# Two layers of a streaming encoder: the norm's weights multiplied in before 1/rms is known, and 1/rms applied together with the residual add

**Profile.** The page is one execution under the profiler, slowest core; times in us unless marked ns, Lnnn a source line. Parts: engine busy times, 40 slices in busy tenths (PEclk is TensorE's granted clock), DMA queues, the critical chain, the costliest instruction groups (busy, mean ns, idle before and its releaser), DMA issues.

```text
span 1386.2 us, 18759 instructions; the slowest of 8 cores (1377.0 to 1386.2 us)
## 1 busy us (share of the span) xinstructions
PE 1315.9 (95%) x6448; PEld 605.1 (44%) x6448; DVE 598.2 (43%) x842; ACT 512.3 (37%) x766; POOL 217.4 (16%) x492
## 2 busy tenths in 40 slices
PE   3977899999999999999999999999999999999997
PEld 2433444444444444444444444444444444444443
DVE  4877655666554345432354344432354222111122
ACT  4656863777843323222133323222133201111110
POOL 3112211100122112011022112011022002000000
PEclk9998999999999999999999999999999999999999
DMA  9999949654589329935558428935458439953042
GB/s 210 194 170 204 205 120 183 111 100 64 91 214 202 115 106 162 166 68 92 99 141 206 133 104 155 161 69 92 92 152 194 125 106 166 173 89 60 8 114 92
DMA packets 50925, 183.89 MB, mean 133 GB/s; under 512 B 5904, under 2 KB 6032, under 8 KB 50576
## 3 DMA queue, kind: packets, MB, share of 16 engines
q0 software_dynamic: 28368, 102.38, 45.3%
q1 hardware_dynamic: 22320, 80.26, 17.4%
q10 hardware_dynamic: 144, 0.05, 0.0%
HBM read 251.48 MB, written 33.55 MB: 206 GB/s over the span
## 4 chain that ended last, share of the span: by engine, by line
PE 85%; DVE 4%; issue 3%; DMA 3%; ACT 3%; POOL 1%; DVEq 0%; POOLq 0%; ACTq 0%; SPq 0%
PE psum L850 41%; PE psum L915 22%; PE psum L859 11%; PE psum L903 7%; DMA wring<-w_sc 2%; PE psum L883 2%; PE psum L925 2%; DMA WORK<-x 1%; DVE WORKB L1097 1%; DVE psum L1083 1%; POOL STAT L1249 1%; DVE A L1122 0%; POOL wring L1271 0%; DVE WORK L1087 0%; PE psum L893 0%
## 5 line engine op out<-in xcount | busy, mean ns | idle before, releaser
L850 PE MATMUL psum<-XN,wring 128*128 128x512 bf16 x2816 | 638.4, 380 | 8.9 <-DVE A L1103 5.2
L850 PEld LDWEIGHTS psum<-XN,wring 128*128 128x128 bf16 x2816 | 274.5, 98 | 337.6 <-issue 16.8
L915 PE MATMUL psum<-wring,A 128*128 128x512 bf16 x1408 | 307.3, 379 | 0.0
L1103 DVE TENSOR_TENSOR A<-A,psum 128x512 bf16<-128x512 bf16 x176 | 120.2, 685 | 296.0 <-PE psum L850 286.1
L859 PE MATMUL psum<-XN,wring 128*128 128x512 bf16 x896 | 220.3, 394 | 8.5 <-DMA wring<-w_sc 4.5
L963 ACT ACTIVATE A<-psum 128x512 bf16<-128x512 f32 x176 | 105.0, 597 | 324.5 <-PE psum L850 324.2
L1083 DVE SCALAR_TENSOR_TENSOR psum<-psum,STAT,GAIN 128x1024 f32<-128x1024 f32 x64 | 82.7, 1292 | 299.1 <-POOL STAT L1249 299.1
L915 PEld LDWEIGHTS psum<-wring,A 128*128 128x128 bf16 x1408 | 137.1, 98 | 162.1
L944 ACT ACTIVATE WORKB<-psum 128x1024 bf16<-128x1024 f32 x64 | 65.5, 1023 | 334.7 <-PE psum L915 253.8
L859 PEld LDWEIGHTS psum<-XN,wring 128*128 128x128 bf16 x896 | 88.1, 101 | 119.3 <-issue 25.2
L903 PE MATMUL psum<-wring,Y 128*128 128x512 bf16 x512 | 119.7, 388 | 10.7 <-DVE Y L1150 8.4
(11 more groups left out here) (116 smaller groups left out, 613.6 us busy)
## 6 DMA issues: line engine op xcount, KB each, us to landing
wring<-w_gu POOLq DMA_DIRECT2D x88, 512.0 KB, 16.3
hbuf<-WORK SPq DMA_DIRECT2D x48, 512.0 KB, 3.5
WORK<-hbuf SPq DMA_DIRECT2D x48, 512.0 KB, 5.2
wring<-w_dn POOLq DMA_DIRECT2D x44, 512.0 KB, 7.1
WORK<-x SPq DMA_DIRECT2D x32, 512.0 KB, 8.9
wring<-w_outs POOLq DMA_DIRECT2D x20, 512.0 KB, 7.1
wring<-w_sc POOLq DMA_DIRECT2D x12, 768.0 KB, 23.8
out<-WORK SPq DMA_DIRECT2D x16, 512.0 KB, 3.1
```

Source lines behind the costliest of these rows:

```text
L850: ins = e.matmul(ps(s.bank), lhsT=W[:, c, s.up * P:(s.up + 1) * P], rhs=XN[s.half][:, c, toks(s.tile)], start=(c == 0), stop=(c == KC - 1))
L915: ins = e.matmul(ps(it.pair + q), lhsT=A[:, c, blk(it.b)], rhs=W[:, c % 2, q * NT:(q + 1) * NT], start=(c == 0), stop=(c == HC - 1))
L1103: e.tensor_tensor(out=a, in0=a, in1=ps(s.bank), op=ALU.mult).then_inc(sems["up"], 1)
```

**Old kernel.**

| | before |
|---|---|
| time, median of 3 runs | 1384.99 us (1384.36 to 1386.15) |
| the profiled execution's own time | 1387.77 us |
| its span on the slowest core | 1386.2 us |
| spans of the 8 cores | 1377.0 to 1386.2 us |
| TensorE matmuls | 1315.9 us busy, 95% of the span |
| VectorE | 598.2 us, 43% |
| ScalarE | 512.3 us, 37% |
| GpSimd | 217.4 us, 16% |
| TensorE's share of the chain that ended last | 85% |

**Computes.**

```python
def rms_norm(x, g):
    y = x * lax.rsqrt(jnp.mean(x * x, axis=-1, keepdims=True) + RMS_EPS)
    return y * g

def reference(x, ...):
    h = x
    for layer in range(2):
        hn = rms_norm(h, norm_mix_pre[layer])
        m = even_mixer(hn, ...) if layer % 2 == 0 else odd_mixer(hn, ...)  # ends with a projection to 1024 columns
        h = h + rms_norm(m, norm_mix_post[layer])
        f = swiglu(rms_norm(h, norm_ffn_pre[layer]), w_gate[layer], w_up[layer], w_down[layer])
        h = h + rms_norm(f, norm_ffn_post[layer])
    return h
```

**Modification.** In step `post2` VectorE first multiplies the projection in PSUM by the norm's weights, as soon as ScalarE's square of it is done; its second instruction multiplies by 1/rms, a factor of each row, and adds the residual, as one scalar_tensor_tensor. The first instruction becomes a plain tensor_tensor. The number of instructions, the buffers and the other engines' programs stay as they are; the product of three factors is formed in another order.

```diff
                 elif k == "post2":
                     it = s.it
                     dve.wait_ge(f"c_gain{it.post}", loaded_gains[it.post])
+                    dve.wait_ge("ssq", it.sq1)
+                    e.tensor_tensor(out=pair(it.pair), in0=pair(it.pair), in1=GAIN[:, it.post, :],
+                                    op=ALU.mult).then_inc(sems["mn"], 1)
+                    dve.wait_ge("mn", it.mv)
                     dve.wait_ge("rstd", it.rs1)
-                    e.scalar_tensor_tensor(out=pair(it.pair), in0=pair(it.pair), scalar=STAT[:, it.st1, 2:3],
-                                           in1=GAIN[:, it.post, :], op0=ALU.mult, op1=ALU.mult).then_inc(sems["mn"], 1)
-                    dve.wait_ge("mn", it.mv)
                     dve.wait_ge(it.loaded[0], it.loaded[1])
-                    e.tensor_tensor(out=hst(it.slot), in0=hst(it.slot), in1=pair(it.pair),
-                                    op=ALU.add).then_inc(sems["hres"], 1)
+                    e.scalar_tensor_tensor(out=hst(it.slot), in0=pair(it.pair), scalar=STAT[:, it.st1, 2:3],
+                                           in1=hst(it.slot), op0=ALU.mult, op1=ALU.add).then_inc(sems["hres"], 1)
```

**Outcome.** The edit saved 0.67% of the run time.

| | before | after |
|---|---|---|
| time, median of 4 executions each | 1385.12 us (1384.36 to 1386.15) | 1375.99 us (1375.18 to 1376.04) |
| ratio after/before | | 0.9933, 95% interval 0.9920 to 0.9947 |
| span of the profiled execution, slowest core | 1386.2 us | 1374.5 us |
| spans of the 8 cores, median | 1380.5 us | 1370.1 us |

The kernel became 9.1 us faster, about twice what was forecast. The median of after counts all four of its executions, one of them disturbed on one die (1621.7 us); its range, the ratio and all medians further on leave such executions out.

What follows compares the result with a forecast made beforehand. TensorE was taken as the bound, busy 95% of the span and carrying 85% of the last-ending chain. Gains 1.0 + 3.0 + 0.9 + 0.4 = 5.3 us, less 0.6, gave 1380.3 us, range 1377.3 to 1384.2.

Steps and rivals of the forecast that it cites:

- The saving of each block: Normalisation after a projection: the product needs only the square and runs while GpSimd works, saving about 1.0 us of wait.
- The early stretch: 92 to 135 us, chain through VectorE: three bare normalisations give 3.0 us; a fourth at 208 us gives 0.9.
- The place at 208 us: A fourth normalisation that shows up in the chain at 208 us, priced at 0.9 us.
- In the long dense stretches TensorE hides all of it: Long dense stretches: VectorE's earlier finish gains nothing there, except 0.4 us where one block's wait still holds TensorE.
- one remaining wait: At 527 us one block's wait still holds TensorE for 0.86 us; 0.4 us of gain added for it.
- The end: Last block, bare path: the last add ends and the last store begins about 1.0 us earlier.
- The way to a slower kernel: New forms cost some 0.5 us more or mixer's VectorE work shifts; early gain lost, near 1388 us; slower 0.05.
- steps that then wait for something else: Taken off the summed gain of 5.3 us: 0.6 us for steps that then wait for something else.

**Why the prediction was right on the mechanism and wrong on the size.**

The main cause of the measured gain: VectorE's product by the norm's weights now runs during the 1.15 us in which it used to wait for GpSimd's 1/rms, so that in most of the 64 blocks VectorE is done 0.98 us sooner (4.96 to 3.98 us from the start of the square). With the same two instruction forms but the old wait ahead of the product the kernel took 1386.2 us beside 1386.2 before, ratio 1.0001 (0.9989 to 1.0014): the earlier start is the whole gain.

It counts only where TensorE stands still behind VectorE, and those places lie in 12 of the 64 blocks: among the first 8, and at four later ones. With the earlier start in the first 8 blocks alone the kernel gained 3.6 us (2.2 to 5.0), in four later blocks alone 4.7 us (3.2 to 6.1), in the other 52 alone nothing that shows (ratio 1.0002, 0.9992 to 1.0012). All together the change took the kernel from 1385.1 to 1376.0 us, ratio 0.9933 (0.9920 to 0.9947).

- **The saving of each block, put at about 1.0 us: right.** It measured 0.98. The product takes 1.23 us and the second pass 1.28, as priced from the passes of before (1.22 and 1.29); 1/rms is ready before the product ends.
- **The early stretch, put at 3.9 us: right in the sum, in part by luck.** The forecast had three normalisations between 92 and 135 us (3.0) and one at 208 us (0.9) on the chain that ended last. With the earlier start in the first 8 blocks alone the kernel gained 3.6 us. The place at 208 us gave its 0.9. From block 0 to block 4, where the three lie, that kernel was about 2.0 us shorter than the kernels that left these blocks alone (97.5 us against 99.4 to 99.5), and the changed kernel 3.2 us (96.3), against the 3.0 forecast. Another 1.0 came from a place the forecast didn't name: at 197 us TensorE had waited 1.11 us for the residual add on seven of eight cores, and after the change on none. The traces of before and after, one execution each, had 5.4 between them.
- **"In the long dense stretches TensorE hides all of it", with 0.4 us for one remaining wait: this is the step that failed, and the main miss.** The dense stretches hide it, but at four places between them they don't: at 436, 749, 1061 and 1150 us of the kernel before, each at the last block of a group of eight, TensorE stood still for 1.66, 1.37, 1.37 and 2.00 us behind VectorE. With the earlier start in these four blocks alone the kernel gained 4.7 us; the forecast had put them at nothing. The one wait that it priced (0.86 us at 527 us) gave nothing: it vanished, and the next wait on the same path grew from 0.79 to 1.76, because VectorE there stands waiting for the 1/rms of another block. GpSimd makes that one only at 523.6 us of the changed kernel, behind weight loads that it is busy issuing from 519.3 to 523.5.
- **How the four could have been seen.** The view of waits of the kernel before had both rows: TensorE waiting for the add of the residual, 3.7 us in three waits with one of 2.0, and TensorE waiting for VectorE's gated product of the feed-forward part, which frees a PSUM bank for it, 5.2 us in four waits. The second names a line that the change doesn't touch. But that product stands in VectorE's queue behind the block's two passes, and so three of the waits for it (1.66, 1.37 and 1.37 us) fell by 0.99 us each, to 0.67, 0.38 and 0.38. The Trainium skill, page PSUM — Partial Sum Buffer, section Engine vs sequencer instructions, says that the queues of ScalarE, VectorE and GpSimd are strictly first in, first out; the trace agrees, since the gated product moved by the same 0.99 us as the passes ahead of it.
- **The clock, not in the prediction.** TensorE's wait at the fourth place, 2.00 us, was followed on four of eight cores by a stretch at 1.2 GHz (mean granted clock 0.76 over 7 us on one of them, 1.00 on one of the others); there the block took 165.3 us instead of 163.6, so 1.7 us more. Behind 0.93 us no core lost its clock. How much of this 1.7 us reached the time of the slowest core is not shown: the four waits by themselves shrank by 4.0 us, the four blocks alone gave 4.7, and 4.0 lies within its interval.
- **The end, put at 1.0 us: wrong, it gave 0.0.** The last store did start 1.0 us sooner, 4.2 us after TensorE's last matmul instead of 5.2, but the span ends 9.49 us after that matmul in both kernels. GpSimd's closing drain takes 7.53 us from its last 1/rms on, and the span ends 0.2 to 0.3 us behind it (1386.0 and 1386.2 us before, 1374.2 and 1374.5 after); the store was through 1.4 us ahead of it before and 2.3 us after. With GpSimd's 1/rms of the last block left out the end came 7.01 to 7.30 us after the matmul. The Trainium skill, page Runtime: NRT & Kernel Launch, section The ~15µs preamble/postamble breakdown, has a closing barrier behind the kernel that waits for all engines. The kernel's own end, ahead of that barrier, is seen here to wait alike: the other engines' last instructions lie at 1386.2 us, behind GpSimd's drain.
- **The way to a slower kernel**, dearer instruction forms by 0.5 us or the mixer's VectorE work shifted behind the block's: not seen. VectorE's busy time is 598.2 us in both.

So the forecast's sum was 1.0 (the end) + 3.9 (early) + 0.4 (one later wait) - 0.6 (steps that then wait for something else) = 4.7 us. The runs have 0.0 + 3.6 + 0.0, and 4.7 for the four places that it left out. Whether the changed kernel's whole gain of 9.3 us by the ratio holds something beyond these 8.3, the intervals don't tell.

**What to carry to other kernels.**

When a change frees one engine's queue sooner, look through the waits for every instruction that stands behind it in that queue, not only for the lines that are edited: a wait on an untouched line can be the one that shrinks. A gain of 1 us in each of 64 places is worth the number of places where the bound engine stands still behind it, so count those, and follow each one step on, to what would hold it next. And ahead of pricing the end of a kernel, look which engine closes last; the last store need not be it.

**What was not expected of the hardware.**

GpSimd's drain at the end of the program took 7.53 us in all kernels here, from the start of the engine's last instruction on, against 4.08 us on TensorE, 1.10 on ScalarE, 1.23 and 1.30 on VectorE and 0.007 on SyncE, so a GpSimd instruction of 0.55 us in the last block held the end of the whole program back by more than 2 us. And behind a wait of TensorE of 2.00 us the granted clock fell to 1.2 GHz on some cores and not on others, in the same program and at the same place: four of eight before the change, five, three and four of eight in the three experiments that kept that wait, none of eight in the three kernels where it was 0.93 us.
